# Whole weight chunks prefetched into a dead buffer, late adaLN sums moved to earlier units, small vectors loaded as rows

**Trace summary.** One profiled execution on the slowest core, in us unless ns is written; L12 is line 12 of the kernel. 1 busy time (PEld: TensorE's weight loads), 2 busy tenths in 40 slices (PEclk: granted clock), 3 DMA queues, 4 the chain that ended last, 5 costly groups with the idle time before them and its releaser, 6 DMA issues. The chain is left out here.

```text
span 877.4 us, 10638 instructions; the slowest of 8 cores (857.8 to 877.4 us)
## 1 busy us (share of the span) xinstructions
PE 804.7 (92%) x4048; PEld 654.3 (75%) x4048; DVE 455.9 (52%) x895; ACT 339.5 (39%) x578; POOL 44.5 (5%) x35
## 2 busy tenths in 40 slices
PE   4398899999999899999999877999997899999998
PEld 3287688878888788887888534555675899999997
DVE  2156878532225476664000366777867554455554
ACT  1316766432225411103111155557754544444441
POOL 0014110000000000000000000000225000000000
PEclk9999999999999999999999989999998999999999
DMA  8777664141115878772187599799753466555621
GB/s 213 193 206 236 229 233 140 49 131 49 48 37 154 254 216 251 214 231 85 49 154 93 128 284 269 193 274 285 231 162 123 120 216 192 192 178 177 178 92 48
DMA packets 122077, 149.31 MB, mean 170 GB/s; under 512 B 17019, under 2 KB 95867, under 8 KB 119931
## 3 DMA queue, kind: packets, MB, share of 16 engines
q1 hardware_dynamic: 109344, 135.30, 53.5%
q0 software_dynamic: 3264, 12.58, 4.1%
q10 hardware_dynamic: 9420, 0.77, 0.9%
HBM read 129.55 MB, written 19.08 MB: 169 GB/s over the span
## 5 line engine op out<-in xcount | busy, mean ns | idle before, releaser
L828 PE MATMUL ps_p<-w_hi,h_hi 128*128 128x512 f32 x544 | 222.0, 408 | 4.1 <-DVE w_lo L665 3.0
L828 PE MATMUL ps_p<-w_hi,h_lo 128*128 128x512 f32 x544 | 214.9, 395 | 0.0
L828 PE MATMUL ps_p<-w_lo,h_hi 128*128 128x512 f32 x544 | 214.4, 394 | 0.0
L828 PEld LDWEIGHTS ps_p<-w_hi,h_hi 128*128 128x128 f32 x544 | 108.1, 199 | 24.5 <-DVE w_lo L665 3.4
L828 PEld LDWEIGHTS ps_p<-w_hi,h_lo 128*128 128x128 f32 x544 | 107.8, 198 | 21.3
L828 PEld LDWEIGHTS ps_p<-w_lo,h_hi 128*128 128x128 f32 x544 | 108.3, 199 | 18.9
L549 ACT COPY done<-ps_p 128x512 f32<-128x512 f32 x32 | 18.7, 588 | 152.0 <-PE ps_p L828 85.8
L1688 DVE TENSOR_TENSOR w_lo<-w_raw,w_hi 128x2048 fp32r<-128x2048 f32 x15 | 34.4, 2293 | 76.0 <-ACT w_hi L1656 76.0
L1726 PE MATMUL ps_h<-h_hi,w_hi 128*128 128x256 f32 x256 | 72.7, 284 | 1.2 <-PEq L1378 1.2
L1726 PE MATMUL ps_h<-h_hi,w_lo 128*128 128x256 f32 x256 | 72.7, 284 | 0.0
L1726 PE MATMUL ps_h<-h_lo,w_hi 128*128 128x256 f32 x256 | 72.7, 284 | 0.0
(11 more groups left out here) (161 smaller groups left out, 1204.5 us busy)
## 6 DMA issues: line engine op xcount, KB each, us to landing
w_raw<-in_mlp_w SPq DMA_DIRECT2D x32, 1024.0 KB, 7.8
ada_late<-in_w_ada SPq DMA_DIRECT2D x16, 1024.0 KB, 6.3
bias<-bias_row SPq DMA_DIRECT2D x8, 2048.0 KB, 14.6
w_raw<-in_da_w_qkv SPq DMA_DIRECT2D x48, 256.0 KB, 4.2
ada_early<-in_w_ada SPq DMA_DIRECT2D x8, 1024.0 KB, 14.3
k_t<-done SPq DMA_DIRECT2D x32, 256.0 KB, 2.5
v<-done SPq DMA_DIRECT2D x32, 256.0 KB, 5.1
k_keys<-k_t SPq DMA_DIRECT2D x32, 256.0 KB, 7.3
```

The lines of the kernel that those rows point to most:

```text
L828: mm = nc.tensor.matmul(ps[u.n % 4][:], h[:, d, tokens], w[:, d], start=(d == 0 and k == 0), stop=(d == DB - 1 and k == 2))
```

**Starting point.**

| | us |
|---|---|
| median of the runs | 879.23 (877.79 to 880.66) |
| the profiled execution | 879.41 |
| its span, slowest core (core 6) | 877.4 |
| spans of the eight cores | 857.8 to 877.4 |
| TensorE busy (matmul) | 804.7 (92%) |
| TensorE weight loads busy | 654.3 (75%) |
| VectorE busy | 455.9 (52%) |
| ScalarE busy | 339.5 (39%) |
| GpSimd busy | 44.5 (5%) |

**Computes.**

```python
mod = jnp.einsum('bd,ldk->lbk', jax.nn.silu(c), w_ada) + b_ada[:, None, :]
shift1, scale1, gate1, shift2, scale2, gate2 = jnp.split(mod[i], 6, axis=-1)
h = modulate(rms_norm(x, norm_mix[i]), shift1, scale1)      # h * (1 + scale) + shift
q, k, v = jnp.split(h @ w_qkv, 3, axis=-1)
q = rms_norm(q.reshape(B, S, DA_HEADS, 2, DA_HEAD_DIM), q_gain) * (DA_HEAD_DIM ** -0.5)
k = rms_norm(k.reshape(B, S, DA_HEADS, 2, DA_HEAD_DIM), k_gain)
lam = (jnp.exp(jnp.sum(lam_q1 * lam_k1)) - jnp.exp(jnp.sum(lam_q2 * lam_k2)) + lambda_init)
# differential attention with rel_bias[t5_bucket(dist)], sub_gain, w_o
x = x + gate1[:, None, :] * y
h = modulate(rms_norm(x, norm_mlp[i]), shift2, scale2)
x = x + gate2[:, None, :] * squared_relu_mlp(h, mlp_w1[i], mlp_w2[i])
```

**Change tried.**

- The projection weights of a chunk are loaded in one go when the chunk before begins: blocks 0 to 3 into the ring `w_raw` as before, blocks 4 to 7 into the buffer `xr`, which holds rows of x only while the row norms are taken. For chunk 1 the second half waits until unit 12.
- The late adaLN sums take place at every second unit from unit 18 (chunk 1, K) to unit 48 (V), where they took place at units 36 to 51 (V) one by one.
- The small vectors are loaded as 67 rows of 128, turned by one TensorE transpose and copied once; the loads are issued before ScalarE's first roundings of the bias table. The four lambda vectors are loaded after the bias row is done.

```diff
@@ -95,12 +96,11 @@
         self.mod = sb("mod", [P, 6 * DB])
         self.affine = sb("affine", [P, 2, DB])
         self.c_silu = sb("c_silu", [P, DB])
-        self.b_ada = sb("b_ada", [P, 6 * DB])
-        self.norm_gain = sb("norm_gain", [P, 2, DB])
         self.neg_lambda = sb("neg_lambda", [P, 1])
-        self.q_gain = sb("q_gain", [P, 1])
-        self.k_gain = sb("k_gain", [P, 1])
-        self.sub_gain = sb("sub_gain", [P, 1])
+        self.columns = sb("columns", [P, VECTORS])
+        self.b_ada = self.columns[:, 0:6 * DB]
+        self.norm_gain = self.columns[:, 6 * DB:8 * DB].rearrange("p (n b) -> p n b", b=DB)
+        self.q_gain, self.k_gain, self.sub_gain = (self.columns[:, n:n + 1] for n in range(8 * DB, VECTORS))
 
 
 class Shared:
...
@@ -237,7 +237,9 @@
     W_CHUNKS = units[-1].chunk + 1
     V0 = values[0].n
     HAND_ON = units[-8].n
-    LATE_AT = {values[m].n: EARLY + m for m in range(CHUNKS - EARLY)}
+    ROWS_DONE = S // P - 4
+    LATE_0 = S // P + 2
+    LATE_AT = {LATE_0 + 2 * m: EARLY + m for m in range(CHUNKS - EARLY)}
 
     with ExitStack() as ctx:
         def sb(name, shape, dt=F32, of=ctx):
...
@@ -346,6 +351,12 @@
 
             if u.n >= 2:
                 eng.wait_ge(done_out[u.n % 2], 16 * (u.n // 2))
+
+        def raw(chunk, d):
+
+            if chunk == 0 or d < RAW:
+                return w_raw[:, d % RAW]
+            return xr[:].rearrange("p t (h n) -> p (t h) n", n=BANK)[:, d - RAW]
 
         def group_at(u, before):
 
...
@@ -387,10 +398,13 @@
                     sp.dma_start(late[:, m % 2], ada_columns(m)).then_inc(late_in[m % 2], 16)
 
                 def load_w(chunk, d):
-                    n = chunk * DB + d
-                    if n >= RAW:
-                        sp.wait_ge(w_lo_ok, n - RAW + 1)
-                    sp.dma_start(w_raw[:, n % RAW], w_v[:, d, columns(chunk)]).then_inc(w_in[n % RAW], 16)
+                    if chunk:
+                        sp.wait_ge(w_lo_ok, chunk * DB)
+                    elif d >= RAW:
+                        sp.wait_ge(w_lo_ok, d - RAW + 1)
+                    if chunk and d >= RAW:
+                        sp.wait_ge(xsd_ok, GROUPS)
+                    sp.dma_start(raw(chunk, d), w_v[:, d, columns(chunk)]).then_inc(w_in[d % RAW], 16)
 
                 def store(u):
                     tokens = slice(u.tile * P, (u.tile + 1) * P)
...
@@ -409,7 +423,7 @@
                         sp.wait_ge(done_out[i], 16 * (V0 // 2))
                     sp.wait_ge(mod_mm, len(SUMMED))
                     shared.load_q(sp, scr, 0)
-                    sp.wait_ge(xsd_ok, GROUPS)
+                    sp.wait_ge(w_lo_ok, W_CHUNKS * DB)
                     for c in range(S // BANK):
                         shared.load_k(sp, scr, 0, c)
                     sp.wait_ge(row_out, 16)
...
@@ -432,15 +446,15 @@
                     load_w(0, d)
                 for u in units:
                     if u.first and u.chunk + 1 < W_CHUNKS:
-                        for d in range(RAW):
+                        for d in range(DB if u.chunk else RAW):
                             load_w(u.chunk + 1, d)
                     if u.n >= 2:
                         store(units[u.n - 2])
                     if u.n + 2 in LATE_AT:
                         load_late(LATE_AT[u.n + 2])
-                    if u.last and u.chunk + 1 < W_CHUNKS:
+                    if u.n == ROWS_DONE:
                         for d in range(RAW, DB):
-                            load_w(u.chunk + 1, d)
+                            load_w(1, d)
                     if u.n == HAND_ON:
                         hand_on()
                         sp.wait_ge(mod_all, 1)
...
@@ -469,21 +483,21 @@
             @block.scalar
             def _(act):
                 def load_small():
-                    col = lambda a: a.rearrange("(b p) -> p b", p=P)
-                    with nc.allow_non_contiguous_dma(reason="columns of small vectors"):
-                        loads = [(keep.b_ada[:, 0:2 * DB], col(ins["b_ada"][0])[:, 0:2 * DB]),
-                                 (keep.norm_gain[:, 0, :], col(ins["norm_mix"][0])),
-                                 (keep.norm_gain[:, 1, :], col(ins["norm_mlp"][0])),
-                                 (keep.sub_gain[:], col(ins["da_sub_gain"][0]))]
+                    row = lambda a: a.rearrange("(b p) -> b p", p=P)
+                    loads = [(vectors[0:6 * DB], row(ins["b_ada"][0])),
+                             (vectors[6 * DB:7 * DB], row(ins["norm_mix"][0])),
+                             (vectors[7 * DB:8 * DB], row(ins["norm_mlp"][0])),
+                             (vectors[8 * DB + 2:8 * DB + 3], ins["da_sub_gain"])]
+                    for n, name in enumerate(("da_q_gain", "da_k_gain")):
                         for half in range(2):
-                            at = slice(half * HD, half * HD + HD)
-                            for to, name in ((keep.q_gain, "da_q_gain"), (keep.k_gain, "da_k_gain")):
-                                loads.append((to[at], ins[name][0].rearrange("(p b) -> p b", b=1)))
-                        for n, name in enumerate(("da_lam_q1", "da_lam_k1", "da_lam_q2", "da_lam_k2")):
-                            loads.append((lam[:, n, :], ins[name].to_broadcast([P, HD])))
-                        assert len(loads) == SMALL
-                        for to, src in loads:
-                            act.dma_start(to, src).then_inc(small_in, 16)
+                            loads.append((vectors[8 * DB + n:8 * DB + n + 1, half * HD:half * HD + HD], ins[name]))
+                    assert len(loads) == SMALL
+                    for to, src in loads:
+                        act.dma_start(to, src).then_inc(small_in, 16)
+
+                def load_lambdas():
+                    for n, name in enumerate(("da_lam_q1", "da_lam_k1", "da_lam_q2", "da_lam_k2")):
+                        act.dma_start(lam[:, n, :], ins[name].to_broadcast([P, HD])).then_inc(c_in, 16)
 
                 def round_hot(n):
 
...
@@ -521,10 +535,10 @@
                 def split(chunk, blocks):
                     for d in blocks:
                         n = chunk * DB + d
-                        act.wait_ge(w_in[n % RAW], 16 * (n // RAW + 1))
+                        act.wait_ge(w_in[d % RAW], 16 * (DB // RAW) * (chunk + 1) if chunk else 16 * (d // RAW + 1))
                         if chunk:
                             act.wait_ge(w_free, (chunk - 1) * DB + d + 1)
-                        nc.scalar.copy(w_hi[:, d], w_raw[:, n % RAW]).then_inc(w_hi_ok, 1)
+                        nc.scalar.copy(w_hi[:, d], raw(chunk, d)).then_inc(w_hi_ok, 1)
 
                 def squares(u):
                     act.wait_ge(unit_mm, u.n + 1)
...
@@ -553,10 +567,10 @@
                 act.wait_ge(const_ok, 1)
                 act.wait_ge(c_in, 16)
                 nc.scalar.activation(ccol[:, 1, :], ccol[:, 0, :], ACT.Exp, scale=-1.0).then_inc(silu_a, 1)
+                load_small()
                 act.wait_ge(hot_in, 16)
                 for n in range(2):
                     round_hot(n)
-                load_small()
                 for n in range(ROWS):
                     bias_row(n)
                     if n + 2 < ROWS:
...
@@ -565,9 +579,7 @@
                         roots(0)
                 act.wait_ge(row_ok, ROWS)
                 act.dma_start(scr.bias_row, row[:]).then_inc(row_out, 16)
-                with nc.allow_non_contiguous_dma(reason="columns of a small vector"):
-                    act.dma_start(keep.b_ada[:, 2 * DB:], ins["b_ada"][0].rearrange("(b p) -> p b", p=P)[:, 2 * DB:]
-                                  ).then_inc(b_in, 16)
+                load_lambdas()
                 split(0, range(RAW))
                 act.wait_ge(mod_ok, 1)
                 for half in range(HALVES):
...
@@ -662,7 +674,7 @@
                     for d in blocks:
                         n = chunk * DB + d
                         dve.wait_ge(w_hi_ok, n + 1)
-                        nc.vector.tensor_tensor(w_lo[:, d], w_raw[:, n % RAW], f32(w_hi[:, d]), ALU.subtract
+                        nc.vector.tensor_tensor(w_lo[:, d], raw(chunk, d), f32(w_hi[:, d]), ALU.subtract
                                                 ).then_inc(w_lo_ok, 1)
 
                 def sums(u):
...
@@ -705,16 +717,18 @@
                 dve.wait_ge(ident_ok, 1)
                 for m in range(EARLY):
                     if m == SCALES + 1:
-                        dve.wait_ge(small_in, 16 * SMALL)
+                        dve.wait_ge(vec_mm, 1)
+                        nc.vector.tensor_copy(keep.columns[:], ps_vec[:, 0:VECTORS]).then_inc(mod_d, 1)
+                        dve.wait_ge(mod_d, 1)
                         dve.wait_ge(direct_mm, sum(m < SCALES for m in DIRECT))
                         dve.wait_ge(mod_mm, sum(m < SCALES for m in SUMMED))
```

(19 more changed lines are left out.)

**Outcome.** The kernel now needs 0.97% less time.

The changed kernel takes 868.48 us (median of 11 runs, 865.1 to 871.75), the kernel before 876.9 us (10 runs of the same comparison). The ratio is 0.9903 with a 95% interval of 0.9881 to 0.9925: 8.5 us faster, within 2%.

A forecast was written before the change was run, and what follows sets the result against it. TensorE was taken to bound the kernel from the first projection at 72 us, and a chain through ScalarE and the adaLN weights before it. Terms -13 - 3 + 4 = -12 gave 867 us, range 860 to 875.

The forecast's parts named there:

- the forecast had it 1 us longer: In the projection stage: whole-chunk prefetch at -3 us and moved late sums at +4 us, taken together.
- Rows instead of columns: Before the first projection: row loads of small vectors end TensorE's 14.47 us idle and bring adaLN blocks earlier; -13 us.
- each of the twelve loads at 6.29 us and more: On ScalarE before its first bias copy: twelve column loads each hold the queue 6.29 us or more; copy at 35.93 us.
- the estimated 8 us: At the start on ScalarE: eight row loads, issued earlier, take 8 us of issue and are done by 14 us.
- the last two adaLN blocks would land 13 to 14 us earlier: Before the first projection: the last two blocks, 2 MB at 251 GB/s, land 13 to 14 us earlier.
- that floor: Before the first projection: transfers set a floor to the earlier landing of the last adaLN blocks; no size given.
- Prefetch of whole chunks: In the projection stage: loading a chunk's weights in one go removes the single wait for a split weight block; -3 us.
- every other chunk boundary already ran without one: In the projection stage: only one wait for a split weight block exists, 3.00 us; other chunk boundaries have none.
- Late sums moved into K and q units: In K and q units: each sum takes 0.35 + 3.61 us, VectorE idles 3.95 us per K unit; +4 us.
- its count of 0.3 us at seven units and 1 us at two: TensorE waits for late sums: 0.3 us at seven K units (+2) and 1 us at two q boundaries (+2).
- The forecast's way to 885 us: A late sum landing late or overfilling its gap blocks VectorE, then TensorE; 2 us at nine sums, +18; no separate chance.

**Why the prediction was right, and where two of its steps were not.**

The forecast was 867 us, 12 us less than the 879 us known then; measured were 8.5 us less, at 868.48 us, and 10.0 us less in the mean span of the eight cores. The total held by luck: two misses stood on opposite sides. Up to the first projection matmul the gain was 6.0 us and not 13, and the projection stage (from that matmul to the last of its kind) got 3.2 us shorter where the forecast had it 1 us longer. That the time itself came within 1.5 us owes something to the kernel before too, which took 876.9 us in the comparison.

**The main cause.** The gain has two sources of like size. With the small vectors loaded as rows alone the kernel took 0.9915 of its time before (7.4 us less), all of it ahead of the first projection matmul. With the whole-chunk weight prefetch alone it took 0.9906 (8.2 us less), all of it in the projection stage. The two together, with the late sums left where they were, took 0.9847 (13.3 us less, where the two add up to 15.6 us; the intervals, 2.5 to 3.5 us to either side, allow the difference). Moving the late sums gives 4 to 5 us of that back, which leaves the 8.5 us.

**Rows instead of columns: -13 us forecast, -6.0 to -7.5 us measured.** With the rows alone the first product starts at 63.3 us in the mean, with the prefetch alone, which leaves the start as it was, at 70.8 us. The mechanism was right, though the forecast put each of the twelve loads at 6.29 us and more. On core 6 only the loads of the two norm vectors held ScalarE's queue so long as columns, 6.29 us and 7.83 us; a third took 4.58 us and the other nine 0.40 to 1.54 us. The norm vectors as rows took 1.15 us and 0.48 us on core 5, all eight row loads 4.4 us instead of the estimated 8 us, and TensorE's 14.47 us of idle time behind them vanished. The Trainium skill, page "DMA: Bandwidth & Descriptors", section "Issuing engines are not separate DMA queues", calls the sequencer time to initiate a DMA usually small relative to the DMA itself; by this trace it is not small for a column of single elements, and the measurement decides. The size was off: the forecast took it that the last two adaLN blocks would land 13 to 14 us earlier because they are issued that much earlier. On core 5 they were issued 13 us earlier (34.9 us against 47.7 us) and the last was in only 7 us earlier (53.5 us against 60.3 us); VectorE now waits 5.3 to 12.2 us for the last of them. One more 1 MB load ahead of those two blocks moved the first product by 4.7 us in the changed kernel, and by about 1 us (0.7 to 1.4 us) in the kernel before, where the DMA engines had 10 nearly idle microseconds. The start had been set by the issue order; now it is set by the transfers, and the forecast named that floor without sizing it. It is more than a matter of bytes over rate. The eight blocks and the two 1 MB loads of x between them are 10.5 MB, which at 297 GB/s I estimate at 35 us, yet on core 5 the last block was in at 53.5 us. From 40 to 50 us the DMA engines were 70% busy there, at 156 GB/s. The first weight blocks and two more loads of x were issued behind it from 34.9 to 47.1 us. Whether they hold the block up, no run here tests.

**The two cores of a pair get there at different times.** In the changed kernel cores 0 and 1 moved 287 and 294 GB/s from 20 to 34 us, and each other pair 575 to 594 GB/s together. From 34 to 48 us the shares part (window, us, busy times, granted clock, DMA share, GB/s); core 0 after:

```profile
34.00:48.00 14.00, 13.33 (x64) 13.16 (x62) 7.96 (x20) 0.31 (x1) 0.00 (x0) 1.00 0.99 298
```

and core 1 after:

```profile
34.00:48.00 14.00, 9.81 (x43) 9.46 (x43) 8.14 (x22) 0.00 (x0) 0.00 (x0) 1.00 0.69 165
```

Core 0 starts its first product at 59.6 us and core 1 at 68.1 us. In the other pairs the difference is 3.2 to 3.9 us, and in both profiles the slowest core of the chip is the late one of its pair. The latest start improved by 4.7 us, the mean by 6.0 us. The Trainium skill, page "HBM Reference", section "Specifications (TRN2)", states that the two cores of a domain share its bandwidth, about 358 GB/s each. Shares that part fit that, but no run here loads with one core of a pair alone, so the sharing itself is not shown; the rate does not show either, as the pairs moved no more than 594 GB/s together in that stretch. Why core 1's DMA engines are only 69% busy while its block is outstanding, no run here settles.

**Prefetch of whole chunks: -3 us forecast, -8 us measured.** The forecast counted the single wait for a split weight block, 3.00 us, and held that every other chunk boundary already ran without one. That step was wrong. Before, the second four blocks of a chunk were issued only when the first four were split, and at the boundary of the two V chunks ScalarE waited 2.85 us for them. What TensorE then waited for, 1.9 to 2.9 us on every core, was the late adaLN sum behind the splits in VectorE's order, so the wait bore the name of the sum. With the prefetch alone that wait was gone on six of eight cores and at most 1.1 us on the others, with the sums where they had been. A third piece, the wait for a normalised unit behind the q boundary (0.83 us on one core), went with it. In all the projection stage was 409.6 us with the prefetch alone and 417.9 us with the rows alone. Of these 8.3 us, 5.0 us are idle time of TensorE. Another 3.2 us are its clock, for which the forecast had no term: with the rows alone the granted clock fell to 0.50 behind the idle time at these boundaries on six of eight cores, and with the prefetch alone it stayed at 1.00 there. In the profiled pair of kernels, before and after, this part of the gain did not come through: after, the granted clock was 0.81 in other stretches of the stage on cores 4 to 7.

**Late sums moved into K and q units: +4 us forecast, +4 to +5 us measured.** A sum of 3.96 us in a gap of 3.95 us leaves TensorE 0.2 to 0.5 us of waiting in five or six of the K units, 1.3 to 1.8 us together. That is less than half of the price. A K unit with a sum takes 6.9 us and one without 5.9 us, where in V units it is 5.95 us and 5.44 us, so six sums cost 0.5 us more apiece than they did; by this count the rest of the 4 us lies around the q chunks, where a sum stands ahead of the splits. The forecast's size was right, its count of 0.3 us at seven units and 1 us at two only roughly. With everything in place (and one more 1 MB load ahead of the stage) the stage took 413.2 us, with the sums put back in the V units 409.3 us. By themselves, in the kernel before, the moved sums made it 2.6 us slower (ratio 1.003, 1.0004 to 1.0056). The move does remove the wait at the boundary of the two V chunks, with the ring as it was: that wait needed both, weights that come late and a sum behind the splits. But the prefetch removes it already, so on top of the prefetch the move buys nothing.

**The other side.** The forecast's way to 885 us was a late sum whose load lands late and blocks VectorE. It did not happen: no wait of TensorE for a late sum after is longer than 0.5 us.

**What to carry to other kernels.**

An issue bottleneck that is removed uncovers the transfer behind it: before taking an idle gap of an engine as gain, add up the bytes that must land by then and divide by the rate of a full stretch with the neighbour core loading too. The result is a lower bound: here it gave 35 us for a block that was in at 53.5 us. A wait that bears the name of one instruction can belong to what stands ahead of it in its engine's order; look one step further back, at what the engine was kept from. A wait of TensorE can cost more than its length, so read the granted clock behind it. And when a change has several parts that aim at the same wait, time them apart: here one of the three cost more than it gave.

**What the runs showed of the hardware.**

- A DMA instruction that loads 1,024 single elements as columns holds ScalarE's queue for 6.29 and 7.83 us (core 6 before); loaded as eight rows of 128 it takes 1.15 and 0.48 us (core 5 after).
- Behind an idle time of 2.80 us TensorE's granted clock was down to 0.50, and its matmuls of 512 columns started 0.43 us apart instead of 0.23 us; on another core of the same run it stayed at 1.00 behind a wait of 2.67 us.
- Two cores of a pair don't finish equal loads together: on cores 0 and 1 after, the sum of the last early block began at 47.0 and 55.6 us. In each pair, (0,1), (2,3), (4,5), (6,7), the first product of the two cores lay 3.6 to 5.3 us apart before and 3.2 to 8.4 us after, and which core came late changed from kernel to kernel.
- One more 1 MB load on each core moved the start of the first product by 4.7 us in the mean, where 297 GB/s gives 3.5 us.
